# The norm between an expert stage and an attention stage: ScalarE normalizes, the affine part moves behind the transposes, GpSimd makes x

## What was changed

The first expert stage's end (i = 0) no longer calls `dve_norm`. VectorE takes only the statistics, and ScalarE writes (x - mean) / deviation straight from the banks to X. TensorE transposes that. Scale and shift are then values of a partition, and are applied when the banks of the transposes are read: by ScalarE while it makes the high part, and by VectorE in a pass of its own ahead of the subtraction. GpSimd later applies scale and shift to X itself, which only the next norm reads. The sum's end is signalled tile by tile; the filler matmuls come ahead of the transposes; one weight split moves; and the next norm's scale and shift are loaded in the attention stage's third group of heads.

```diff
+        def dve_hat(e, c):
+            ...
+            e.wait_ge(moe_half[0], 1)
+            for t in range(2):
+                e.bn_stats(st4[:, t, 0, :], banks[2 * t][:, :])
+            for t in range(2):
+                r, m = rstd[:, t:t + 1], mv2[:, t, :]
+                e.wait_ge(moe_end[0], t + 1)
+                then(e.bn_stats(st4[:, t, 1, :], banks[2 * t + 1][:, :]))
+                then(e.bn_aggr(m, st4[:, t, :, :]))
+                e.tensor_scalar(r, m[:, 1:2], 1e-5, None, ALU.add).then_inc(*variance.mark(1, t))
+                e.wait_ge(*deviation.at(1, t))
+                then(e.reciprocal(r, r))
+                e.tensor_scalar(nm[:, t:t + 1], m[:, 0:1], r, -1.0, ALU.mult, ALU.mult).then_inc(*shifted.mark(t))
+
+        def act_hat(e):
+            for t in range(2):
+                r = rstd[:, t:t + 1]
+                e.wait_ge(*variance.at(1, t))
+                e.activation(r, r, ACT.Sqrt).then_inc(*deviation.mark(1, t))
+                e.wait_ge(*shifted.at(t))
+                for h in range(2):
+                    e.activation(X3[:, t, h * 512:h * 512 + 512], banks[2 * t + h][:, :], ACT.Identity, bias=nm[:, t:t + 1],
+                                 scale=r).then_inc(*x_hat.mark(t, h))
+
+        def act_xt_affine(e):
+            g, b = par("lg"), par("lt")
+            for i in range(8):
+                P = banks[4 + i // 2][:, i % 2 * 256:i % 2 * 256 + 256]
+                e.wait_ge(*turned.at("stick", i // 2))
+                e.activation(XT3[0][:, i, :], P, ACT.Identity, bias=b[:, i:i + 1],
+                             scale=g[:, i:i + 1]).then_inc(*xt_high.mark("stick", i // 2, i % 2))
+
+        def dve_xt_affine(e, c):
+            g, b = par("lg"), par("lt")
+            for i in range(8):
+                P = banks[4 + i // 2][:, i % 2 * 256:i % 2 * 256 + 256]
+                y = hat[i % 2]
+                e.wait_ge(*turned.at("stick", i // 2))
+                e.wait_ge(*xt_high.at("stick", i // 2, 1))
+                e.tensor_scalar(y, P, g[:, i:i + 1], b[:, i:i + 1], ALU.mult, ALU.add).then_inc(*c.chain.mark())
+                e.wait_ge(*c.chain.now())
+                j = e.tensor_tensor(XT3[1][:, i, :], y, XT3[0][:, i, :].bitcast(F32), ALU.subtract)
+                if i % 2:
+                    j.then_inc(*xt_low.mark("stick", i // 2))
+
+        def pool_affine(e, c):
+            ...
+            e.wait_ge(*turned.at("stick", 3))
+            for t in range(2):
+                x = X3[:, t, :]
+                e.tensor_tensor(x, x, GB[:, 0:1024], ALU.mult).then_inc(*c.chain.mark())
+                e.wait_ge(*c.chain.now())
+                e.tensor_tensor(x, x, GB[:, 1024:2048], ALU.add).then_inc(*affine_done.mark(t))
 ...
 (act_stick, in the loop over groups of heads)
+                if g == 2:
+                    e.wait_ge(*affine_done.at(1))
+                    act_norm_load(e, 2)
 ...
 (spread, in pe_slots)
+                    if p == 7 and h:
+                        j.then_inc(moe_end[i], 1)
 ...
 (pe_program)
-                    pe_turn(e, "stick", X3, normed_x(1), lambda: idle(2, banks[0]))
+                    idle(2, banks[7])
+                    pe_turn(e, "stick", X3, lambda t: x_hat.at(t, 1))
                     pe_stick(e)
 ...
 (act_program)
-                    act_xt(e, "stick", None)
-                    act_norm_load(e, 2)
+                    act_xt_affine(e)
+                    act_split(e, c, index[("sb_v", 0), 1])
                     act_stick(e, c)
 ...
-                act_norm(e, 2 * i + 1, None if i else lambda: act_split(e, c, index[("sb_v", 0), 1]))
+                if i:
+                    act_norm(e, 3)
+                else:
+                    act_split(e, c, index[("sb_v", 0), 0])
+                    act_hat(e)
 ...
 (dve_program)
-                    dve_xt(e, "stick", None)
+                    dve_xt_affine(e, c)
+                    dve_split(e, c, index[("sb_v", 0), 1])
                     dve_stick(e, c)
 ...
-                dve_norm(e, c, 2 * i + 1, None)
-                if i == 0:
+                if i:
+                    dve_norm(e, c, 3, None)
+                else:
+                    dve_hat(e, c)
                     dve_split(e, c, index[("sb_v", 0), 0])
 ...
 (pool_program)
             pool_ssm(e, c)
+            pool_affine(e, c)
             pool_stick(e, c)
```

More of the change, by code:

```diff
@@ L27 @@
 PARAMS = [("bre", 512), ("bim", 512), ("n1", 8), ("nm", 8), ("n2", 8), ("lb", 8), ("hgn", 1), ("qn", 64), ("kn", 64), ("lre", 16),
-          ("lim", 16), ("ldt", 16), ("sd", 4), ("ps", 4), ("rb", 16), ("rw", 128)]
+          ("lim", 16), ("ldt", 16), ("sd", 4), ("ps", 4), ("rb", 16), ("rw", 128), ("lg", 8), ("lt", 8)]
 CONSTS = [("ident", 128), ("ones", 128), ("tri", 128), ("strict", 128), ("neg", 128), ("nbias", 384),
@@ L1522, in dve_norm @@
                             e.bn_stats(st4[:, u, 0, :], banks[2 * u][:, :])
-                        e.wait_ge(moe_end[i // 2], 1)
+                        e.wait_ge(moe_end[i // 2], 2)
                     s = e.bn_stats(st4[:, t, 1, :], src[1])
@@ L1541, in dve_norm, with then @@
             e.wait_ge(*x_new.now())
+        x_hat, shifted, affine_done = signal("x_hat"), signal("shifted"), signal("affine_done")
+        nm = small(2)
+        hat = [place(f"hat{i}", rest + 8192 + 256 * i, 256) for i in range(2)]
+        def dve_hat(e, c):
+            def then(s):
+                s.then_inc(*c.chain.mark())
+                e.wait_ge(*c.chain.now())
[11 more added lines that the diff above has]
+                e.tensor_scalar(nm[:, t:t + 1], m[:, 0:1], r, -1.0, ALU.mult, ALU.mult).then_inc(*shifted.mark(t))
@@ L1543, in normed_x @@
+        def pool_affine(e, c):
+            e.wait_ge(l_g, 32)
+            e.wait_ge(l_b, 32)
+            e.wait_ge(*turned.at("stick", 3))
+            for t in range(2):
+                x = X3[:, t, :]
+                e.tensor_tensor(x, x, GB[:, 0:1024], ALU.mult).then_inc(*c.chain.mark())
+                e.wait_ge(*c.chain.now())
+                e.tensor_tensor(x, x, GB[:, 1024:2048], ALU.add).then_inc(*affine_done.mark(t))
         def normed_x(i):
@@ L2027, in spread @@
                                p == 7 and y == 1)
+                    if p == 7 and h:
+                        j.then_inc(moe_end[i], 1)
                 if p == 7:
-                    j.then_inc((moe_half, moe_end)[h][i], 1)
+                    if h == 0:
+                        j.then_inc(moe_half[i], 1)
                 else:
@@ L2233, in pe_dense @@
             e.sem_inc(moe_half[i], 1)
-            e.sem_inc(moe_end[i], 1)
+            e.sem_inc(moe_end[i], 2)
         def act_dense(e, c, f):
@@ L2500, in _layout @@
          "rb": np.broadcast_to(x["router_bias_2"].reshape(1, 16), (128, 16)),
-         "rw": x["router_w_2"].reshape(8, 128, 16).transpose(1, 0, 2).reshape(128, 128)}
+         "rw": x["router_w_2"].reshape(8, 128, 16).transpose(1, 0, 2).reshape(128, 128),
+         "lg": colpart(x["ln_ffn_g_2"][0], 8), "lt": colpart(x["ln_ffn_b_2"][0], 8)}
     for n, key in (("bre", "s5_b_re_2"), ("bim", "s5_b_im_2")):
```

## The program it belongs to

```python
def layer_norm(x, g, b):
    mu = jnp.mean(x32, axis=-1, keepdims=True)
    var = jnp.mean(jnp.square(x32 - mu), axis=-1, keepdims=True)
    return (x32 - mu) * lax.rsqrt(var + LN_EPS) * g + b

for i in range(2):
    if i == 0:
        ...
    else:
        mix = stick_breaking_attention(x @ sb_w_qkv[j]) @ sb_w_out[j]
    x = layer_norm(DEEPNORM_ALPHA * x + mix, ln_mix_g[i], ln_mix_b[i])
    ple = (p[i] @ ple_w_proj[i]) * jax.nn.sigmoid(x @ ple_w_gate[i])
    ffn = grouped_moe(x, ...)
    x = layer_norm(DEEPNORM_ALPHA * x + ffn + ple, ln_ffn_g[i], ln_ffn_b[i])
```

## The kernel as it stood

| | |
|---|---|
| median of 3 runs | 1286.23 us (1284.73 to 1291.83) |
| the profiled execution | 1290.86 us, span 1289.0 us |
| busy, share of the span | TensorE 96%, VectorE 47%, ScalarE 37%, GpSimd 16% |
| chain that ended last | TensorE 88%, VectorE 5%, DMA 4%, ScalarE 2% |
| the expert stage's last matmul ends | about 888.4 us into the span |
| granted TensorE clock, 890 to 900 us | 0.83; 1.00 in the 10 us on either side |

### One profiled run, no edit

How to read it: one execution, slowest core, us unless ns; L and a number is a source line. 1 busy time by engine, 2 the same in 40 slices (tenths; PEclk the granted TensorE clock), 3 DMA queues, 4 the chain that set the end, 5 groups by cost and what they waited for, 6 DMA issues and landing times.

```text
span 1289.0 us, 17981 instructions
## 1 busy us (share of the span) xinstructions
PE 1237.1 (96%) x7640; PEld 895.6 (69%) x7640; DVE 606.5 (47%) x814; ACT 473.3 (37%) x643; POOL 206.1 (16%) x207
## 2 busy tenths in 40 slices
PE   6999999999999999999899999997999899999996
PEld 6999997887799999888684343433898784334332
DVE  6654456855676765637771111115466671111113
ACT  5634434657446434424341111113487441111111
POOL 0000000230299993012000000000032200000000
PEclk9999999999999999979899999999999999999998
DMA  9555553541545555423879999999533589999994
GB/s 385 193 188 196 174 186 132 196 163 66 171 164 191 174 191 196 172 75 106 319 284 395 421 427 427 427 425 405 185 109 107 190 348 380 426 426 427 427 426 197
DMA packets 49045, 338.30 MB, mean 262 GB/s; under 512 B 5441, under 2 KB 5441, under 8 KB 10177
## 3 DMA queue, kind: packets, MB, share of 16 engines
q1 hardware_dynamic: 47232, 330.53, 66.5%
q10 hardware_dynamic: 1728, 6.55, 1.3%
HBM read 336.02 MB, written 1.05 MB: 262 GB/s over the span
## 4 chain that ended last, share of the span: by engine, by line
PE 88%; DVE 5%; DMA 4%; ACT 2%; issue 1%; SPq 0%; ACTq 0%; DVEq 0%
PE pb L179 87%; DMA ring<-in_moe_w 2%; DMA XN<-in_ln_b 1%; DVE halves L309 1%; DMA ring<-in_ffn_w 1%; DVE Xs L1540 1%; ACT halves L301 1%; DVE Xs L412 1%; PE pb L1995 1%; PE pb L373 0%; DVE XN L349 0%; DVE Xs L414 0%; DVE Xs L1535 0%; DVE p L1701 0%; DVE SM L1516 0%
## 5 line engine op out<-in xcount | busy, mean ns | idle before, releaser
L309 DVE TENSOR_TENSOR halves<-ring,halves 128x2048 fp32r<-128x2048 f32 (+1 forms) x122 | 284.5, 2348 | 130.6 <-ACT halves L301 130.4
L179 PE MATMUL pb<-XTh,halves 128*128 128x256 f32 x1856 | 339.1, 283 | 6.8 <-DVE XTl L401 4.8
L179 PEld LDWEIGHTS pb<-XTh,halves 128*128 128x128 f32 x1856 | 291.5, 192 | 9.6 <-issue 4.1
L179 PE MATMUL pb<-XTl,halves 128*128 128x256 f32 x928 | 262.6, 283 | 0.0
L301 ACT CAST halves<-ring 128x2048 fp32r<-128x2048 f32 (+1 forms) x122 | 227.6, 1873 | 77.7 <-PE pb L179 72.0
L179 PEld LDWEIGHTS pb<-XTl,halves 128*128 128x128 f32 x928 | 178.0, 192 | 0.7
L179 PE MATMUL pb<-halves,XTh 128*128 128x512 f32 x512 | 160.1, 394 | 0.0
L179 PE MATMUL pb<-ring,gather 128*64 128x512 f32 x608 | 137.9, 595 | 0.0
L2128 DVE TENSOR_TENSOR slots_h<-slots_silu,pb 128x256 f32<-128x256 f32 x32 | 13.5, 422 | 233.8 <-ACT slots_silu L2090 233.8
L179 PEld LDWEIGHTS pb<-halves,XTh 128*128 128x128 f32 x512 | 95.3, 189 | 20.2 <-issue 0.4
L179 PE MATMUL pb<-halves,HTh 128*128 128x512 f32 x352 | 108.9, 390 | 0.0
(11 more groups left out here) (357 smaller groups left out, 1421.2 us busy)
## 6 DMA issues: line engine op xcount, KB each, us to landing
ring<-in_moe_w SPq DMA_DIRECT2D x122, 1024.0 KB, 15.5
ring<-in_ffn_w SPq DMA_DIRECT2D x66, 1024.0 KB, 4.9
extra<-in_moe_w SPq DMA_DIRECT2D x62, 1024.0 KB, 15.4
ring<-in_w_tok SPq DMA_DIRECT2D x10, 1024.0 KB, 4.9
ring<-in_ple_gate SPq DMA_DIRECT2D x8, 1024.0 KB, 5.0
extra<-in_moe_w SPq DMA_DIRECT2D x12, 512.0 KB, 26.0
ring<-in_w_out SPq DMA_DIRECT2D x4, 1024.0 KB, 4.9
ring<-in_ab_out SPq DMA_DIRECT2D x4, 1024.0 KB, 5.0
```

The lines of the kernel that those rows point to most:

```text
L179: return e.matmul(out, l, r, start=start, stop=stop, **kw)
L309: e.tensor_tensor(l, raw_of(n), h.bitcast(F32), ALU.subtract).then_inc(*low.mark(n))
```

## A guess before measuring

Only what moves or interrupts TensorE's 33 us projection run counted: a start 2.5 us earlier, nearly all lost in a new wait of about 2 us, left 0.2 to 0.3 us, so 1286.0 us, 8 in 10 between 1282.5 and 1289.5.

## Timing with the edit

The kernel now needs 0.91% more time.

| | before | after |
|---|---|---|
| median (runs) | 1286.28 us (7) | 1297.28 us (7) |
| ratio to before, 95% interval | | 1.0091 [1.0074, 1.0108] |
| profiled execution, span | 1290.86, 1289.0 us | 1298.03, 1296.2 us |
| last expert matmul ends (E) | 888.4 us | 883.6 us |
| TensorE's unbroken run of projections ends | 932.9 us | 940.0 us |

The change costs 11 us. The two profiled executions differ by only 7.2 us because the one of before happened to reach E 4.7 us later (over all six traces of this case E lies between 883.6 and 888.7 us). So the stretch from E on is the one to compare: 11.9 us longer, and nothing of it is given back later.

A forecast was written before the change was run, and what follows sets the result against it.

The forecast's parts named there:

- GpSimd's scale and shift of x: GpSimd's passes over X, which only the next norm reads: tens of microseconds to spare, so no cost counted.
- The price of 0.42 us: VectorE's passes on the first transposed pair: four of about 0.42 us each, after two ScalarE passes of 0.49 us.
- a fall of the clock: TensorE's wait for the second value block lets its clock fall, costing 2 to 4 us, about 1289.
- the strongest way to the other side: TensorE's clock falls in the new wait, or GpSimd's passes slow VectorE's: either costs 2 to 4 us, about 1289.
- The front: Gap from last expert matmul to value projection: first transposed pair a good 3 us earlier, projection perhaps 2.5 us earlier.
- The new wait behind the transposes: VectorE's 7.0 us for x delays the second value block's split; TensorE waits about 2 us, losing nearly the whole lead.
- a gain of 0.2 to 0.3 us: What remains at the second value block: ready at 904.6, against reached at about 904.9 before.

## Review

### Why the prediction was wrong

The forecast was 1286.0 us, no change that can be told, between 1282.5 and 1289.5; measured were 1297.28 us, 0.91% more [0.74, 1.08].

**The main cause: GpSimd's passes block VectorE.** The prediction said that GpSimd's scale and shift of x had tens of microseconds to spare, and left them out of the sum. The slack is there, but the step failed all the same: it counted when GpSimd's result is needed, not what its passes do to VectorE beside them. VectorE makes the low part of the transposed x (what its rounded copy leaves out) in eight pairs of a multiply-add and a subtraction. Four of these subtractions, 0.42 us alone, took 1.7 to 2.0 us beside GpSimd's four passes of 2.4 to 2.6 us, each ending 0.27 or 0.28 us behind the pass. With the start of GpSimd's passes alone moved back some 21 us, the kernel took 1290.1 us instead of 1297.3, and the stretch from the last expert matmul to the end of the projections was 6.8 us shorter. The subtractions themselves account for 6.1 of that, by the difference of the eight pairs (13.5 against 7.4 us). The price of 0.42 us that the prediction used was right for a subtraction alone, but its row read one input from PSUM, while the change's subtraction reads two from SBUF. With the subtraction reading one input from PSUM and GpSimd left in place, they took 0.42 us beside GpSimd too, and the kernel 1292.9. The prediction named this, beside a fall of the clock, as the strongest way to the other side, but at 2 to 4 us and 1289, with no row for it.

The Trainium skill, "SBUF — State Buffer", section "SBUF: two separate sides", states the mechanism: VectorE and GpSimd share a pair of ports as an exclusive lock, which a VectorE operation with two SBUF inputs wants against a GpSimd operation that reads SBUF; whoever starts first holds it for the whole instruction and the other blocks. The traces agree as far as they go: the ends 0.27 us behind the pass, the 0.42 us with a PSUM input, and a GpSimd pass stretched from 2.4 to 4.5 us by a VectorE operation with two SBUF inputs (a weight split) that it met. The ports themselves show in no trace, and no run here has a GpSimd pass that doesn't read SBUF.

**The front: fillers behind a pause.** The prediction let the transposes begin once the first tile's x is ready, gave the two filler matmuls that the change puts ahead of them no time, and put the first transposed pair 5.9 us behind the last expert matmul; it came 10.5 us behind. TensorE stood 4.6 to 4.9 us after the last expert matmul in every trace here, before and after. Before, this was nearly hidden, as x came 3.9 us behind that matmul and the transposes began 1.0 us later:

```profile
890.94 1.30 DVE Xs L1540
892.24 1.00 issue
```

The change makes the first tile's x ready 3.2 us behind that matmul, into the pause, where it buys little: with the fillers left out the transposes still began only 4.8 us behind it, against 4.9 before, and the first pair came 7.2 us behind. The change puts the two fillers behind the pause and ahead of the transposes, where they take 3.8 us at a granted clock of 0.50, the lower level of 1.2 GHz. With the fillers alone left out the stretch from the last expert matmul to the end of the projections was 3.6 us shorter, though the median fell only from 1297.3 to 1296.3 us, within the runs' uncertainty; together with the later GpSimd passes the kernel took 1287.4, against 1290.1 with those alone. The step that failed is the start of the transposes. The row "issue" of 1.00 us ahead of them (time for which the profile shows no wait) fits the end of that pause, as the pause is as long there as in the other traces; what TensorE waits for in it stays open.

**The new wait behind the transposes: right.** The prediction said that VectorE's two passes over each eighth of x, about 7.0 us in all, hold back the split (the making of the low part) of the second block of value weights, and eat the lead. Without GpSimd beside them they took 7.4 us. In the kernel with GpSimd's passes later and no fillers, TensorE's second block starts the moment its split is done. Where the prediction left a gain of 0.2 to 0.3 us, the stretch there is 1.5 us longer than before, mainly because VectorE's first pair began 8.2 us behind the last expert matmul and not 6.9, which fits the pause. In the times (1287.4 us, ratio to the kernel before 1.0002 [0.9987, 1.0018]) the difference can't be told from none. So freed of its two side costs the change is what was forecast: no difference that can be told.

**The clock.** The prediction feared a fall of the clock in the new wait. It fell earlier, around the pause, and again behind the transposes. The windows of the changed kernel (length, busy us of TensorE, of its loads, VectorE, ScalarE, GpSimd; granted clock; DMA share, GB/s):

```profile
888.00:892.00 4.00, 3.63 (x5) 1.46 (x6) 1.55 (x1) 0.83 (x2) 0.00 (x0) 0.50 1.01 426
...
904.00:908.00 4.00, 2.87 (x7) 2.31 (x8) 3.90 (x8) 0.00 (x0) 0.80 (x1) 0.50 0.00 0
908.00:912.00 4.00, 4.00 (x13) 3.16 (x12) 3.97 (x4) 0.00 (x0) 0.00 (x0) 0.64 0.00 0
```

and of the kernel before:

```profile
892.00:896.00 4.00, 2.77 (x10) 2.25 (x11) 3.87 (x8) 1.50 (x2) 0.00 (x0) 0.57 1.01 426
896.00:900.00 4.00, 2.93 (x15) 1.84 (x14) 3.56 (x4) 1.72 (x4) 0.00 (x0) 1.00 0.88 365
```

Before, the clock was back at its upper level, 2.4 GHz, when the projections began, and the granted clock stayed at 1.00 to the end of the projections. In the changed kernel TensorE ran out of work again for 5.4 us behind the transposes, and the first value block ran largely at half clock. Its last matmuls, and the first of the second block:

```profile
910.42 0.84 PE L179 MATMUL pb<-halves,XTh 128*128 128x512 f32 x2
...
912.01 0.63 PE L179 MATMUL pb<-halves,XTh 128*128 128x512 f32 x2
```

The second block's split was done at about 910.9 (the first of four of 2.2 us each, from 908.66), so here TensorE came 1.1 us after it and didn't wait for it; with GpSimd's passes later TensorE did wait, and went on 0.04 us behind the split. So about 1 us of the 6.8 us that GpSimd's place costs is the slow clock, and the rest of the slow matmuls' time is hidden behind VectorE. That share is worked out from the rows, not isolated by a run.

### What to carry to other kernels

Work handed to an idle GpSimd is not free because its result is needed late: look at what VectorE does in the same microseconds, and start GpSimd where VectorE reads PSUM, or where nobody waits for what VectorE makes. Before a result is made earlier, check that the engine that takes it isn't held by something else until then; a short "issue" row between a result and its first use may be the end of a much longer pause. Filler matmuls that kept a waiting engine busy are themselves waited for once the wait goes away.

### What the runs showed of the hardware

- A GpSimd tensor-tensor pass over 128x1024 float32 takes 2.4 us (2.3 to 2.6), and a VectorE subtraction with two SBUF inputs that meets it ends 0.27 or 0.28 us behind it, wherever in the pass it began (0.42 us alone). In the other direction a GpSimd pass that met a split of 2.3 us took 4.3 to 4.5 us. With one input in PSUM the same subtraction wasn't touched (0.42 us).
- After the last expert matmul TensorE did nothing for 4.61 to 4.87 us in all six traces, with or without fillers, and although x was ready 1.6 us before the end of it in the kernel without fillers. At this place its program leaves the taken arm of a runtime branch, past the other arm's code. The Trainium skill, "Runtime: NRT & Kernel Launch", section "Instruction fetch mechanics", says that a taken branch to a page outside the current window has to fetch it before going on. Three packets of the instruction queues move in those microseconds in each trace, but no run here shows that TensorE waits for them; a kernel without the other arm was not tried.
